# Where weight pieces and low keys are split in a decoder block, and in what runs some pieces are read

## The diff under test

Four things. The splits of weight pieces 4 to 9 stand at other places of ScalarE's and VectorE's orders: 4 and 5 before the loop over the forget-gate heads, 6 to 9 in its last pass. The forget-gate products wait for the copy out of their own bank only, not for all eight. VectorE makes the low keys of attention head 1 before those of head 0, and the scores of head 0 wait for both. Pieces 16 to 30 are stored in memory row block by row block, so that a partition's part of a piece is read as four runs of 2 KB (two of 4 KB for piece 30) and not as one of 8 KB. The turn of the queries moves from the first to the second half of the first attention-value tile.

```diff
+ROWS_APART = range(16, W["ff1", 0])
...
-            return pieces[at:at + P * piece_words(w)].rearrange("(q c) -> q c", q=P)
+            found = pieces[at:at + P * piece_words(w)]
+            if w in ROWS_APART:
+                return found.rearrange("(k q n) -> q k n", q=P, k=PIECES[w][2])
+            return found.rearrange("(q c) -> q c", q=P)
...
-            pe.wait_ge(v_out, TT)
             pe.wait_ge(late_lo, 3)
             for n in range(NHG):
                 for hf in range(2):
                     if n >= 2:
                         pe.wait_ge(f_out, n - 1)
+                    else:
+                        pe.wait_ge(v_out, 5 + 2 * n + hf)
...
-            between = {(0, 3): turn_queries, (0, 7): lambda: turn_keys(3), (1, 3): lambda: state(3), (5, 3): same_token,
+            def turn_last():
+                turn_queries()
+                turn_keys(3)
+
+            between = {(0, 7): turn_last, (1, 3): lambda: state(3), (5, 3): same_token,
...
-                pe.wait_ge(k_low, h + 1)
+                pe.wait_ge(k_low, max(h + 1, 2))
...
# ScalarE
+            weights_high(4, 5)
             for n in range(NHG):
...
                 sigmoid_rest(T_FB[i], D, f_exp)
-                if n == 0:
-                    weights_high(4, 5)
                 if n == NHG - 1:
-                    weights_high(8)
+                    weights_high(6, 7)
                 act.wait_ge(f_ready, n + 1)
                 A(F(T_FB[i]), F(T_FB[i]), ACT.Ln).then_inc(f_log, 1)
-                if n == NHG - 2:
-                    weights_high(6)
-                elif n == NHG - 1:
-                    weights_high(9)
+                if n == NHG - 1:
+                    weights_high(8, 9)
...
-                if n == NHG - 2:
-                    weights_high(7)
...
# VectorE
+            weights_low(4, 5)
             for n in range(NHG):
...
-                if n == 0:
-                    weights_low(4, 5)
                 if n == NHG - 1:
+                    weights_low(6, 7, 8)
                     keys_turned(2)
-                    weights_low(8)
+                    weights_low(9)
...
-                    weights_low(9)
...
-                if n == NHG - 2:
-                    weights_low(6, 7)
...
+            keys_low(1)
             dve.wait_ge(w_used, W["ga", 0])
             keys_low(0)
...
-                if h + 1 < NFX:
+                if 0 < h < NFX - 1:
                     keys_low(h + 1)
```

More of the change, by code:

```diff
@@ L390, in load_piece @@
                     sp.wait_ge(w_used, W["ga", 0])
-                sp.dma_start(F(w_lo_at(w), piece_words(w)), packed_piece(w)).then_inc(w_landed[slot], 16)
+                to = F(w_lo_at(w), piece_words(w))
+                if w in ROWS_APART:
+                    to = to.rearrange("q (k n) -> q k n", k=PIECES[w][2])
+                sp.dma_start(to, packed_piece(w)).then_inc(w_landed[slot], 16)
             def load_x(t):
@@ L1705, in packed_pieces @@
         w = w.reshape(-1, P, w.shape[-1])[k0:k0 + k, :, at:at + n]
-        found.append(w.transpose(1, 0, 2).ravel())
+        found.append(w.ravel() if len(found) in ROWS_APART else w.transpose(1, 0, 2).ravel())
     return {"pieces": np.concatenate(found)}
```

## The program it belongs to

```python
h = layer_norm(x, ln0_g, ln0_b)
proj = jnp.einsum('bsd,dn->bsn', h, w_in[i])
(hg_q, hg_f, hg_i, hg_g, fx_q, fx_k, fx_v, fx_f, gate_a, gate_b) = jnp.split(proj, split_at, axis=-1)
y_a = hgrn2_branch(hg_q, hg_f, hg_i, hg_g, lb, hg_norm_g[i])   # S_t = diag(f_t) S_{t-1} + (1 - f_t) i_t^T
y_b = fox_branch(fx_q, fx_k, fx_v, fx_f, fox_fb[i])            # causal softmax attention, 8 heads of 64
merged = (jax.nn.sigmoid(gate_a) * jnp.einsum('bsc,cd->bsd', y_a, w_a[i])
          + jax.nn.sigmoid(gate_b) * jnp.einsum('bsc,cd->bsd', y_b, w_b[i]))
mix = jnp.einsum('bsd,de->bse', merged, w_o[i])
h = layer_norm(DEEPNORM_ALPHA * h + mix, ln1_g[i], ln1_b[i])
ff = jnp.einsum('bsf,fd->bsd', jnp.square(jax.nn.relu(jnp.einsum('bsd,df->bsf', h, w_ff1[i]))), w_ff2[i])
ple = jax.nn.sigmoid(jnp.einsum('bsd,de->bse', h, w_pg[i])) * jnp.einsum('bsp,pd->bsd', p[i], w_p[i])
h = layer_norm(DEEPNORM_ALPHA * h + ff + ple, ln2_g[i], ln2_b[i])
```

## The kernel as it stood

| what | value |
|---|---|
| time, median of 3 runs | 451.96 us (448.69 to 460.82) |
| profiled execution | 451.46 us |
| its span, slowest of 8 cores | 449.6 us (442.7 to 449.6) |
| TensorE matmul (PE) busy | 423.3 us, 94% |
| VectorE (DVE) busy | 324.6 us, 72% |
| ScalarE (ACT) busy | 246.4 us, 55% |
| chain that ended last | PE 71%, DVE 16%, DMA 6%, ACT 4%, issue 2% |

### One profiled run, no edit

How to read it: one execution, slowest core, us unless ns; L and a number is a source line. 1 busy time by engine, 2 the same in 40 slices (tenths; PEclk the granted TensorE clock), 3 DMA queues, 4 the chain that set the end, 5 groups by cost and what they waited for, 6 DMA issues and landing times.

```text
span 449.6 us, 5624 instructions; the slowest of 8 cores (442.7 to 449.6 us)
## 1 busy us (share of the span) xinstructions
PE 423.3 (94%) x2250; PEld 354.5 (79%) x2250; DVE 324.6 (72%) x415; ACT 246.4 (55%) x305; POOL 13.7 (3%) x15
## 2 busy tenths in 40 slices
PE   7999999998999999999999869999899999999992
PEld 6568878886889999988888748878577888888882
DVE  4788880867995481278404957988999999999845
ACT  3655751544763331256304846865747777887620
POOL 0000000600000000310000000000000000000000
PEclk9999999999999999999999979999999999999997
DMA  7977005000560800083002699990599999999901
GB/s 197 317 228 246 1 0 188 0 1 0 162 216 7 269 9 1 1 246 128 1 0 82 202 341 376 327 286 23 186 321 332 344 346 344 345 340 332 382 4 47
DMA packets 15866, 80.70 MB, mean 179 GB/s; under 512 B 3544, under 2 KB 3928, under 8 KB 7520
## 3 DMA queue, kind: packets, MB, share of 16 engines
q1 hardware_dynamic: 14880, 78.77, 52.3%
q10 hardware_dynamic: 960, 1.57, 1.3%
HBM read 78.24 MB, written 0.52 MB: 175 GB/s over the span
## 4 chain that ended last, share of the span: by engine, by line
PE 71%; DVE 16%; DMA 6%; ACT 4%; issue 2%; SPq 1%; DVEq 0%; ACTq 0%
PE pair L492 60%; DVE fast L1257 5%; DMA fast<-fast 3%; DMA plain<-in_pieces 3%; PE pair L791 2%; DVE plain L1392 2%; PE pair L672 1%; PE pair L784 1%; PE pair L535 1%; PE pair L557 1%; PE pair L900 1%; PE pair L625 1%; DVE plain L1397 1%; PE pair L774 1%; DVE plain L1294 1%
## 5 line engine op out<-in xcount | busy, mean ns | idle before, releaser
L492 PE MATMUL pair<-fast 128*128 128x512 f32 (+2 forms) x1620 | 347.0, 371 | 6.0 <-DVE fast L1257 3.2
L492 PEld LDWEIGHTS pair<-fast 128*128 128x128 f32 x1620 | 277.3, 189 | 60.3 <-DVE fast L1257 3.0
L1257 DVE TENSOR_TENSOR fast<-plain,fast 128x2048 fp32r<-128x2048 f32 (+1 forms) x65 | 147.6, 2293 | 8.8 <-ACT fast L949 8.6
L949 ACT CAST fast<-plain 128x2048 fp32r<-128x2048 f32 (+1 forms) x65 | 122.9, 1911 | 21.0 <-PE pair L492 13.4
L978 ACT ACTIVATE plain<-pair,begin 128x128 f32<-128x128 f32 x64 | 23.4, 472 | 8.1 <-PE pair L535 6.0
L954 ACT ACTIVATE rstd<-mv,eps 128x1 f32<-128x1 f32 x10 | 3.0, 300 | 29.1 <-DVE mv L1278 14.4
L1527 DVE CAST fast<-fast 64x512 fp32r<-64x512 f32 x4 | 1.7, 422 | 23.4 <-PE pair L492 23.4
L1147 ACT COPY plain<-pair 128x1024 f32<-128x1024 f32 x4 | 4.1, 1015 | 23.3 <-PE pair L492 23.3
L791 PEld LDWEIGHTS pair<-plain 128*128 128x128 f32 x128 | 15.5, 191 | 0.7
L1380 DVE TENSOR_SCALAR plain<-plain,omlb,lb 128x1024 f32<-128x1024 f32 x4 | 3.2, 810 | 16.9 <-ACT plain L960 16.9
L791 PE MATMUL pair<-plain 128*128 128x64 f32 x128 | 15.1, 271 | 0.0
(11 more groups left out here) (175 smaller groups left out, 376.5 us busy)
## 6 DMA issues: line engine op xcount, KB each, us to landing
plain<-in_pieces SPq DMA_DIRECT2D x63, 1024.0 KB, 15.3
plain<-in_x SPq DMA_DIRECT2D x7, 512.0 KB, 14.3
plain<-in_pieces SPq DMA_DIRECT2D x2, 1040.0 KB, 8.6
plain<-in_pieces SPq DMA_DIRECT2D x4, 512.0 KB, 11.1
plain<-in_ln_g SPq DMA_DIRECT2D x3, 512.0 KB, 12.5
plain<-in_ln_b SPq DMA_DIRECT2D x3, 512.0 KB, 13.7
fast<-fast ACTq DMA_DIRECT2D x12, 128.0 KB, 8.6
plain<-in_x SPq DMA_DIRECT2D x2, 256.0 KB, 3.6
```

What stands on the lines that cost most here:

```text
L492: ins = mm(o, stationary, moving, start=first and i == 0, stop=last and i == 2)
L949: nc.scalar.copy(R(w_hi_at(w), n), F(w_lo_at(w), n)).then_inc(w_hi, 1)
L1257: V.tensor_tensor(R(w_lo_at(w), n), F(w_lo_at(w), n), R(w_hi_at(w), n).bitcast(F32), ALU.subtract).then_inc(w_lo_dve, 1)
```

## Measured

The edit saved 1.2% of the run time.

The kernel took 445.46 us (443.71 to 446.11, four runs) where it had taken 450.92 us (448.69 to 460.82, four runs); the ratio is 0.988, with a 95% interval of 0.985 to 0.992.

What follows compares the result with a forecast made beforehand. TensorE, busy 423.3 of 449.6 us, was taken as the bound, so only its waits could pay: 451.96 - 2.8 (gate stage) - 3 (attention) = about 446 us, 440 to 453 in 8 cases of 10.

Steps and rivals of the forecast that it cites:

- The forecast of 446 us: Whole kernel: 451.96 us less 2.8 in the gate stage and 3 in attention; within 2% given 0.79.
- The gate stage was put at 2.8 us: Gate stage: TensorE waits summing to 3.8 us go, about 1 us is put back, about 2.8 us are left.
- waits of 0.7, 1.60 and 1.50 us: TensorE's gate-stage waits: at the projection's start, before the first state, before the second half of the attention values.
- about 1 us that was to come back: Gate stage, an estimate: pieces 6 to 8 stand ahead of the third masking, and the query turn meets the last key turn.
- the row of 0.7: Start of the gate projection: waiting for each bank singly can spare TensorE's 0.7 us wait.
- the row of 1.60: First state: masked keys should be ready before TensorE comes, so its 1.60 us wait goes.
- The attention stage was put at 3 us: Third head's scores: 4.5 us key-copy wait and lower clock, together 6.2 us; at most some 4 to be had, 3 taken.
- ScalarE's weight piece caps this gain: Attention: ScalarE waits 5.62 us for a piece until 264.61 us, holding the third exponential; at most some 4 us gained.
- head 1's early low keys bring nothing: Attention: head 1's early low parts bring TensorE sooner to the same wait, so nothing is counted.
- The danger named, a slower weight stream: Weight loads: four times the packets land ScalarE's piece up to 5.62 us later, about 455 us; slower by over 2% 0.06.

## Review

### Why the prediction was right in its sum and wrong in its terms

The main cause of the gain is the gate stage: with its part alone (the splits of pieces 4 to 9 moved, banks waited for singly, the query turn moved) the mean span of the cores fell by 4.2 us of the 5.9 us that the whole change brought. The rest is the key copy, which landed sooner with the weights read in runs of 2 KB: alone they brought 1.9 us, and 2.2 us on top of everything else.

- **The forecast of 446 us** was met, 445.46 us, but by a term that was too small and one that was too large. That the two errors, some 1.3 us each, cancel is luck.
- **The gate stage was put at 2.8 us** (waits of 0.7, 1.60 and 1.50 us, less about 1 us that was to come back) and gave 4.3 us on the slowest core, 0.24 of them there before the stage began, so 4.06 us. The failing step is mostly the 1 us put back for the splits of pieces 6 to 8 ahead of the third masking of the keys and for the query turn beside the last key turn. Only 0.29 us came back, TensorE's wait for VectorE's product of the output gate, ahead of the second attention-value tile; no state product waited. The other waits were worth a little more than their rows: 1.19 - 0.24 = 0.95 us at the start of the forget gates for the row of 0.7, and 3.06 - 1.19 = 1.87 us at the first state for the row of 1.60. Both of the longer ones went as the prediction said, by the traces: without the split of pieces 4 and 5 in its chain the first masking came 6.0 us sooner (100.44 for 106.48 us), and piece 9 is split before the last scan (125.06 for 133.19 us). Which of these moves brought how much was not run.
- **The attention stage was put at 3 us** and gave 1.7 us on the slowest core. That runs of 2 KB let the copy land sooner is shown: with them alone the first copy landed 8.9 us after its issue in the mean of the cores, for 10.7 before. The term was too large because the copy is still late on the slower cores (10.2 to 11.4 us there, for 11.6 to 12.8 before), so that the third head's scores still wait 3.04 us and the lower clock that follows stays whole: the next twelve matmuls took 4.87 us, before 4.66. Moving two loads of 512 KB each (rows of a normalisation) from ahead of the next weight piece to five pieces later took that wait away on every core, so what is left of the wait is due to these loads, by their bytes or by their kind.
- **That ScalarE's weight piece caps this gain,** at some 4 us, did not come into play on the slowest core, where the copy still set the pace. The piece came 4.0 us sooner (260.59 for 264.61 us), a little less than the 4.3 us that the gate stage had given, and ScalarE waited 6.01 us for it, 5.62 before; but TensorE waited for the third exponential in neither trace. Nor did the piece hold that exponential before, as the prediction read it: it waited 0.35 us for the maximum of the scores, 2.1 us after the piece's cast had ended. Where the copy came early, ScalarE did become the limit: with the runs of 2 KB alone no wait for the copy was left on the slowest core, and TensorE waited 1.8 us there for the second head's exponential, which a weight piece had held.
- **That head 1's early low keys bring nothing** was right: with all but the 2 KB runs the mean span was 441.9 us, with the gate part alone 441.5 us, and TensorE's wait of 0.96 us for VectorE, which they removed, came back in its wait for the copy, 4.8 us for 3.8. The gate part and the runs of 2 KB, each alone, add up to 6.1 us of the whole change's 5.9.
- **The danger named, a slower weight stream,** did not set the end: with the 2 KB runs alone the kernel gained 1.9 us in the mean span. But there is a sign of it: ScalarE's cast of the same weight piece began 16.0 us after the first head's scores in the mean of the changed kernel's eight cores, 14.3 us before, and 14.8 us with the 2 KB runs alone. One execution of each kernel does not settle it.

The weights and the copies go by two queues of the profile (78.77 MB and 1.57 MB), and it counts 5,504 more packets after (21,370 for 15,866), which is three more for each of 128 partitions of 14 pieces and one more for each of piece 30: one packet of the profile for each run. The Trainium skill, in "DMA: Bandwidth & Descriptors", section "Queues, rings and completion order", says that each DMA engine takes the queues it has work for in turn, a whole packet at a time. That the copies landed sooner where the weights' runs were shorter fits this; how many runs an engine takes in one turn no run here shows.

### What to carry to other kernels

Read a gain stage by stage from the same instruction in both traces: here a sum of 5.8 us that came out as 5.5 to 6.0 hid one term half as large again as forecast and one little more than half as large. Work that engines beside the critical one do inside a chain (here the splits of weights not needed yet) delayed what stood behind it, and moving it ahead of the chain cost nothing where those engines stood idle: VectorE had idled 13.9 us before the first gate. When a small copy between buffers landed depended on the bulk loads beside it: with the weights' runs cut from 8 to 2 KB the first copy took 8.9 us for 10.7, and with two loads moved from ahead of it as well it took 6.9 to 7.7 us on every core.

### What the runs showed of the hardware

Cores with the same program at the same place did not get the same service. The first key copy of the cores 0 and 1, 2 and 3, 4 and 5, 6 and 7 took 8.3 and 11.6, 8.7 and 12.8, 12.3 and 9.4, 10.2 and 12.3 us in the profiled execution before, and 10.8 and 8.4, 7.7 and 10.2, 7.5 and 10.2, 11.4 and 7.3 us after. Which one of a pair was the later changed in three of the four pairs. Before, the four late cores all had spans of about 449.5 us and the others of 442.7 to 444.2 us, so the cores with the late copy set the kernel's time there. One late core to a pair is no rule, though: with everything but the runs of 2 KB the cores 2 and 3 took 12.0 and 12.3 us, and with the gate-stage part alone the cores 0 and 1 took 10.0 and 9.4. With the two loads moved, all eight landed within 6.9 to 7.7 us. Whether two cores share something here was not tried.

TensorE's clock on the slowest core after, by stretches (us, PE busy, PE loads, VectorE, ScalarE, GpSimd, then PEclk, DMA share, GB/s):

```profile
246.80:255.70 8.90, 8.10 (x51) 6.67 (x49) 7.12 (x7) 6.53 (x7) 0.00 (x0) 1.00 1.00 195
255.70:258.70 3.00, 0.02 (x1) 0.00 (x0) 1.22 (x1) 0.00 (x0) 0.00 (x0) 0.87 1.06 302
258.70:261.00 2.30, 2.24 (x6) 1.88 (x7) 0.05 (x1) 0.41 (x1) 0.00 (x0) 0.50 1.05 273
261.00:265.50 4.50, 4.50 (x14) 3.49 (x13) 4.40 (x5) 4.38 (x6) 0.00 (x0) 0.58 1.05 393
265.50:269.00 3.50, 3.50 (x30) 3.32 (x29) 1.28 (x2) 2.81 (x3) 0.00 (x0) 1.00 1.05 341
```

The clock fell within the wait, from 1.00 (2.4 GHz) to 0.50 (1.2 GHz), and the work behind it ran at the lower level before it rose again; twelve matmuls that took 3.01 us at the full clock took 4.87 us, and the scores ahead of them, which take 1.07 us for the fourth head, took 1.95. Behind a wait of 3 us the work thus took 2.7 us longer. With the wait of 4.5 us before, the clock fell to 0.50 as well, the scores took 1.95 us and the matmuls 4.66: the 1.5 us by which the wait became shorter brought none of this back.
